# Expert gate and up products as three products of split parts, with one split per expert on GpSimd

## The edit

The gate and up product of a block becomes three float32r products for each of the eight row tiles: x low by w high, x high by w high, x high by w low. ScalarE writes x high out of PSUM and VectorE x low. GpSimd splits the gate and up pages of each expert once, the high part into one of two sets (XHIGH), the low part over the weights themselves. TensorE now waits for the count of experts split. One set of high parts lies where the ring of weight units was, so the first four units of the next stage are loaded after the last gate product. The block loads move from GpSimd's queue to ScalarE's. The down product stays as it was.

```diff
+        with ExitStack() as third:
+            third.enter_context(nc.sbuf_tensor("experts_skip", [P, 21 * S], f32r))
+            XLOW = third.enter_context(nc.sbuf_tensor("experts_lo", [P, 18 * S], f32r))
+            XHIGH = third.enter_context(nc.sbuf_tensor("experts_hi", [P, 10 * S], f32r))
...
-            emptied[use_x[b]], emptied[use_g[b]] = (xT_ready, b + 1), (up_ready, b + 1)
+            emptied[use_x[b]], emptied[use_g[b]] = (xTlo_ready, b + 1), (up_ready, b + 1)
...
-        XT = [Wp[12], Bp[6]]
+        XTHI, XTLO = [Wr[12][:, :], Wr[35][:, :]], [Wr[4][:, :], Wr[5][:, :]]
...
+        HI_AT = [6 * S, 0]
...
                     if e == 1:
+                        sp.wait_ge(expert_dma[0], 16)
+                        sp.sem_inc(expert_loaded, 1)
                         sp.wait_ge(mm_done, done(P_ROUTE))
...
                     sp.dma_start(xw[:, (e % XBUF) * XPG * S:(e % XBUF + 1) * XPG * S], w_moe[e]).then_inc(expert_dma[e % XBUF], 16)
-                    if e >= 1:
+                    if e >= 2:
                         sp.wait_ge(expert_dma[(e - 1) % XBUF], 16 * ((e - 1) // XBUF + 1))
                         sp.sem_inc(expert_loaded, 1)
+                sp.wait_ge(blocks_done, sp.value_load(R("ends_i")[0:1, N_EXP - 3:N_EXP - 2].bitcast(i32), min_val=1, max_val=NBLK + 1))
...
-                if u == U_IN2 + RING:
+                if u == U_IN2:
                     experts()
+                    sp.wait_ge(mm_done, done(use_g[NBLK - 1]))
...
+            def split_expert(e):
+
+                pool.wait_ge(expert_loaded, e + 1)
+                for p in range(4):
+                    at_lo, at_hi = ((e % XBUF) * XPG + p) * S, HI_AT[e % 2] + p * S
+                    hi, w = XHIGH[:, at_hi:at_hi + S], xw[:, at_lo:at_lo + S]
+                    pool.tensor_copy(hi, w).then_inc(expert_hi, 1)
+                    pool.wait_ge(expert_hi, 4 * e + p + 1)
+                    lo = pool.tensor_tensor(XLOW[:, at_lo:at_lo + S], w, hi.bitcast(f32), ALU.subtract)
+                lo.then_inc(expert_split, 1)
+            split_expert(0)
...
-            for b in range(NBLK):
-                if b >= 2:
-                    pool.wait_ge(mm_done, done(use_x[b - 2]))
-                pool.dma_start(XB[b % 2], x_slots[b * P:(b + 1) * P, :]).then_inc(block_loaded[b % 2], 16)
+            for e in range(1, N_EXP):
+                split_expert(e)
...
-                pe.wait_ge(expert_loaded, pe.value_load(R("wait_i")[0:1, b:b + 1].bitcast(i32), min_val=1, max_val=N_EXP))
-                pe.wait_ge(xT_ready, b + 1)
+                his[b] = pe.value_load(R("hi_i")[0:1, b:b + 1].bitcast(i32), min_val=HI_AT[1], max_val=HI_AT[0])
+                pe.wait_ge(expert_split, pe.value_load(R("wait_i")[0:1, b:b + 1].bitcast(i32), min_val=1, max_val=N_EXP))
+                pe.wait_ge(xTlo_ready, b + 1)
                 ps = slot(use_g[b])
                 for k in range(NT):
-                    mm = pe.matmul(ps[:, 0:HALF], XT[b % 2][:, k * P:(k + 1) * P], xw[:, bass.ds(pages[b] + k * HALF, HALF)],
-                                   start=(k == 0), stop=(k == NT - 1))
+                    xhi, xlo = XTHI[b % 2][:, k * P:(k + 1) * P], XTLO[b % 2][:, k * P:(k + 1) * P]
+                    whi, wlo = XHIGH[:, bass.ds(his[b] + k * HALF, HALF)], XLOW[:, bass.ds(pages[b] + k * HALF, HALF)]
+                    pe.matmul(ps[:, 0:HALF], xlo, whi, start=(k == 0), stop=False)
+                    pe.matmul(ps[:, 0:HALF], xhi, whi, start=False, stop=False)
+                    mm = pe.matmul(ps[:, 0:HALF], xhi, wlo, start=False, stop=(k == NT - 1))
                 mm.then_inc(mm_done, 1)
...
-                act.activation(XT[b % 2], PS[bank(use_x[b])][:, :], ACT.Copy).then_inc(xT_ready, 1)
+                act.activation(XTHI[b % 2], PS[bank(use_x[b])][:, :], ACT.Copy).then_inc(xT_ready, 1)
+                if b + 2 < NBLK:
+                    act.dma_start(XB[b % 2], x_slots[(b + 2) * P:(b + 3) * P, :]).then_inc(block_loaded[b % 2], 16)
...
+            ts(R("fq"), R("fe"), 0.5, -0.25, ALU.mult, ALU.add)
...
+            link(dve.tensor_copy(R("hi_i").bitcast(i32), R("fq")))
...
+            def block_xlo(b):
+                dve.wait_ge(xT_ready, b + 1)
+                if b >= 2:
+                    dve.wait_ge(mm_done, done(use_g[b - 2]))
+                dve.tensor_tensor(XTLO[b % 2], PS[bank(use_x[b])][:, :], XTHI[b % 2].bitcast(f32), ALU.subtract).then_inc(xTlo_ready, 1)
...
-            for t in range(1, NBLK + 2):
-                for lag, stage in ((1, block_up), (2, block_y), (1, block_hT)):
+            for t in range(NBLK + 2):
+                for lag, stage in ((0, block_xlo), (1, block_up), (2, block_y), (1, block_hT)):
```

More of the change, by code:

```diff
@@ L84, in build @@
             Wr = [second.enter_context(nc.sbuf_tensor(f"work_part{t}", [P, S], f32r)) for t in range(37 + RING)]
+        with ExitStack() as third:
+            third.enter_context(nc.sbuf_tensor("experts_skip", [P, 21 * S], f32r))
+            XLOW = third.enter_context(nc.sbuf_tensor("experts_lo", [P, 18 * S], f32r))
+            XHIGH = third.enter_context(nc.sbuf_tensor("experts_hi", [P, 10 * S], f32r))
+        with ExitStack() as fourth:
+            fourth.enter_context(nc.sbuf_tensor("pages_skip", [P, 21 * S], f32))
+            xw = fourth.enter_context(nc.sbuf_tensor("pages", [P, 18 * S], f32))
         hT = sb("hT", [P, NT, S])
@@ L132, in build @@
         expert_loaded, blocks_done = sem("expert_loaded"), sem("blocks_done")
+        expert_hi, expert_split, xTlo_ready = sem("expert_hi"), sem("expert_split"), sem("xTlo_ready")
         block_loaded = [sem(f"block_loaded{i}") for i in range(2)]
@@ L453, in build @@
               "p1i": (1040, 8), "p2i": (1048, 8), "wait_i": (1056, NBLK), "page_i": (1088, NBLK), "ends_i": (1120, 16),
-              "tot": (1152, 128), "base": (1280, 144), "cmp": (1424, 16 * NBLK), "ntok": (1936, 16)}
+              "tot": (1152, 128), "base": (1280, 144), "cmp": (1424, 16 * NBLK), "ntok": (1936, 16), "hi_i": (1952, NBLK)}
         routing = W[:, 8:10, :].rearrange("p a b -> p (a b)")
@@ L466, in build @@
         HAT = [Wp[1][:, 0:F_EXP], Wp[1][:, F_EXP:2 * F_EXP]]
-        YB = [Wp[2], Wp[3], Wp[4]]
+        YB = [Wp[2], Wp[3], Wp[6]]
         LOGIT = Wp[22][0:20, :]
-        xw = W[:, 13:13 + XBUF * XPG, :].rearrange("p a b -> p (a b)")
+        HI_AT = [6 * S, 0]
         YG = [Wp[13 + i] for i in range(2 * NT)]
@@ L886, in _ @@
             pe.wait_ge(dispatch_ready, 1)
-            pages = {}
+            pages, his = {}, {}
             def block_x(b):
@@ L1294, in _ @@
             act.wait_ge(x_scattered, 16 * 2 * NT)
+            for b in range(2):
+                act.dma_start(XB[b], x_slots[b * P:(b + 1) * P, :]).then_inc(block_loaded[b], 16)
             def block_xT(b):
@@ L1868, in _ @@
             link(dve.tensor_copy(R("wait_i").bitcast(i32), R("fq")))
+            ts(R("fq"), R("fe"), 0.5, -0.25, ALU.mult, ALU.add)
+            ts(R("fq"), R("fq"), MAGIC, None, ALU.add)
+            ts(R("fq"), R("fq"), MAGIC, None, ALU.subtract)
+            stt(R("fq"), R("fq"), -2.0, R("fe"), ALU.mult, ALU.add)
+            ts(R("fq"), R("fq"), float(HI_AT[1] - HI_AT[0]), float(HI_AT[0]), ALU.mult, ALU.add)
+            link(dve.tensor_copy(R("hi_i").bitcast(i32), R("fq")))
             ts(R("fq"), R("fe"), 1.0 / XBUF, -1.0 / XBUF, ALU.mult, ALU.add)
```

## The program it belongs to

```python
g_weight, g_idx = lax.top_k(softmax(xf @ w_group + b_group), 1)        # one of 4 groups
e_val, e_idx = lax.top_k(e_logits_of_that_group, 2)                    # two of its 4 experts
...
gate = jnp.einsum('nd,edf->nef', xf, w_gate)      # 16 experts, 1024 -> 256
up   = jnp.einsum('nd,edf->nef', xf, w_up)
act  = jax.nn.silu(gate) * up * combine[:, :, None]
out  = jnp.einsum('nef,efd->nd', act, w_down)     # 256 -> 1024
```

## Baseline

| | before |
|---|---|
| time, median of 3 runs | 2521.1 us |
| profiled execution, its own time | 2511.18 us |
| its span in the trace | 2509.4 us |
| TensorE busy (PE) | 2378.3 us, 95% |
| VectorE busy (DVE) | 1123.6 us, 45% |
| GpSimd busy (POOL) | 751.0 us, 30% |
| ScalarE busy (ACT) | 574.0 us, 23% |
| share of the chain of waits on TensorE | 91% |

### Profiler output for the unedited kernel

One profiled execution on the slowest core, in us unless ns is written; L12 is line 12 of the kernel. 1 busy time (PEld: TensorE's weight loads), 2 busy tenths in 40 slices (PEclk: granted clock), 3 DMA queues, 4 the chain that ended last, 5 costly groups with the idle time before them and its releaser, 6 DMA issues.

```text
span 2509.4 us, 27827 instructions
## 1 busy us (share of the span) xinstructions
PE 2378.3 (95%) x11094; PEld 1758.5 (70%) x11094; DVE 1123.6 (45%) x1827; ACT 574.0 (23%) x778; POOL 751.0 (30%) x481
## 2 busy tenths in 40 slices
PE   7999999998998499999699999899999999999996
PEld 6888799997885244444444336868888888888885
DVE  7995444445423011111576867554443233133144
ACT  3100265676622011111121003312111011011011
POOL 2332534344420300000302772024233323332321
PEclk9999999999999799999899999979999999999998
DMA  4232122222424566832511220001111111111101
GB/s 152 77 117 84 50 71 70 76 79 81 135 76 160 216 270 266 320 143 75 186 53 34 75 76 26 18 18 57 45 47 38 59 49 38 64 44 38 63 26 76
DMA packets 74637, 228.69 MB, mean 91 GB/s; under 512 B 5200, under 2 KB 37072, under 8 KB 69648
## 3 DMA queue, kind: packets, MB, share of 16 engines
q1 hardware_dynamic: 55856, 140.60, 16.3%
q0 software_dynamic: 13040, 61.68, 6.9%
q10 hardware_dynamic: 5616, 24.64, 2.4%
HBM read 173.42 MB, written 53.48 MB: 90 GB/s over the span
## 4 chain that ended last, share of the span: by engine, by line
PE 91%; DVE 3%; issue 2%; DMA 1%; ACT 1%; POOL 1%; SPq 0%; DVEq 0%; POOLq 0%; ACTq 0%
PE ps L736 14%; PE ps L738 14%; PE ps L740 14%; PE ps L902 8%; PE ps L828 7%; PE ps L690 7%; PE ps L918 4%; PE ps L805 4%; PE ps L814 3%; PE ps L748 2%; PE ps L718 2%; PE ps L995 1%; PE ps L1014 1%; PE ps L893 1%; PE ps L720 1%
## 5 line engine op out<-in xcount | busy, mean ns | idle before, releaser
L736 PE MATMUL ps<-work_part 128*128 128x512 f32 x1568 | 483.9, 390 | 0.8 <-DVE work L2176 0.8
L740 PE MATMUL ps<-work_part 128*128 128x512 f32 x1568 | 482.8, 389 | 0.0
L738 PE MATMUL ps<-work_part 128*128 128x512 f32 x1216 | 374.4, 389 | 0.0
L554 POOL CAST work_part<-ring 128x1024 fp32r<-128x1024 f32 (+2 forms) x116 | 113.3, 977 | 818.5 <-PE ps L740 680.4
L740 PEld LDWEIGHTS ps<-work_part 128*128 128x128 f32 x1568 | 294.4, 188 | 61.3
L736 PEld LDWEIGHTS ps<-work_part 128*128 128x128 f32 x1568 | 293.7, 188 | 62.2 <-DVE work L2176 1.3
L558 POOL TENSOR_TENSOR work_part<-ring,work_part 128x1024 fp32r<-128x1024 f32 (+2 forms) x116 | 266.9, 2301 | 15.5 <-PE ps L1101 6.3
L738 PEld LDWEIGHTS ps<-work_part 128*128 128x128 f32 x1216 | 228.3, 188 | 47.4
L902 PE MATMUL ps<-work 128*128 x496 | 219.1, 595 | 1.1 <-SPq L499 0.7
L828 PE MATMUL ps<-work,hT 128*128 128x64 f32 x1600 | 195.8, 273 | 2.6 <-ACT hT L1221 2.1
L828 PEld LDWEIGHTS ps<-work,hT 128*128 128x128 f32 x1600 | 189.9, 193 | 4.6 <-ACT hT L1221 2.4
(11 more groups left out here) (338 smaller groups left out, 3208.7 us busy)
## 6 DMA issues: line engine op xcount, KB each, us to landing
work<-w_moe SPq DMA_DIRECT2D x16, 3072.0 KB, 11.2
ring<-w_up_units SPq DMA_DIRECT2D x44, 512.0 KB, 3.3
ring<-w_in_units SPq DMA_DIRECT2D x42, 512.0 KB, 3.4
x_slots<-hT SPq DMA_DIRECT2D x31, 512.0 KB, 3.5
work<-x_slots POOLq DMA_DIRECT2D x31, 512.0 KB, 4.2
y_slots<-work ACTq DMA_DIRECT2D x31, 512.0 KB, 2.6
ring<-w_down_units SPq DMA_DIRECT2D x24, 384.0 KB, 3.1
s_turns<-work ACTq DMA_DIRECT2D x8, 1024.0 KB, 4.0
```

The costliest lines, as they stand in the source:

```text
L554: pool.tensor_copy(WHI[n % 2][:, 0:cols], w).then_inc(whi_ready, 1)
L736: pe.matmul(ps[:, c], whi[:, w], hi[k][:, c], start=(k == 0), stop=False)
L738: pe.matmul(ps[:, c], whi[:, w], lo[k][:, c], start=False, stop=False)
L740: mm = pe.matmul(ps[:, c], wlo[:, w], hi[k][:, c], start=False, stop=(k == len(hi) - 1))
```

## Expected

TensorE was taken to bound the expert stage, now waiting for GpSimd's splits. Waits 132 + clock 36 + routing 1 - products 53 = +116 us, giving 2637 us, range 2575 to 2705.

## On the chip

The kernel now needs 4.5% more time.

| | before | after |
|---|---|---|
| time, median | 2522.2 us (4 runs) | 2631.6 us (4 runs, 2630.9 to 2637.1) |
| ratio to before | | 1.045, 95% interval 1.042 to 1.048 |
| profiled execution, its own time | 2511.2 us | 2631.8 us |
| span in its trace | 2509.4 us | 2629.9 us |
| first gate product to last down product | 850.65 to 1208.17: 357.5 us | 857.34 to 1318.7: 461.4 us |

The change made the kernel 109.5 us slower (difference of the medians). The page of the kernel after; in it L927 to L929 are the three gate and up products, L624 and L626 GpSimd's split.

The account below looks back on a forecast made before the run.

Parts of the forecast that it names:

- The three products save 1.7 us a block, 53 us.: Expert stage on TensorE: 24 split products take 5.4 us against 7.13, saving 1.7 us in each of 31 blocks, 53 us.
- ScalarE's block loads and VectorE's extra subtraction have time to spare.: Expert stage: ScalarE's loads and VectorE's extra subtraction have a block of slack; no cost was put on them.
- The split of expert e begins behind the last down product of expert e-2: Expert stage: GpSimd's split, near 13.7 us, starts that late; 13 us lost for an expert of one block, 3 for two.
- Of the fourteen splits that TensorE waits for, nine stand behind an expert of one block and five behind one of two, 132 us.: Expert stage waits: nine times 13 us plus five times 3 us, 132 us.
- The clock costs 4 us at each of nine stalls, 36 us.: TensorE in the expert stage: after about 14 us idle the clock comes back late, 4 us for each of nine stalls.
- Routing adds about 1 us.: Routing: six extra operations add about 1 us.
- The strongest way to the other side: Expert stage: most splits hide, the clock holds, 53 us outweigh the waits, about 2490 us; faster by over 1% given 0.06.

## Afterwards

### Why the prediction was right, and which of its terms were off

Forecast was 2637 us, 116 us above the kernel before; measured were 2631.6 us, 109.5 us above. **The main cause is that GpSimd's split of an expert (13.7 us) starts only when the last down product of the expert two before is done, at a point where TensorE has 1.1 us of work left: TensorE waited 14 times, 115.9 us in sum.** The same splits, released when the last gate product of that expert is done, take the kernel to 2541.7 us, and without the splits it takes 2491.7 us.

Step by step:

- *The three products save 1.7 us a block, 53 us.* Right in kind, too large. The pitch of undisturbed blocks fell from 11.40 to 9.99 us, by 1.41 us, and over the stage about 41 us were saved (357.5 us before, less the 316 that are left of 461.4 without waits and slow clock). The forecast took 7.13 us for the old product from a block behind a short wait and up to the end of its last matmul, which overlaps the down product, and 5.4 us for the new one from matmuls in a row, start to start. Measured alike, from the first gate product's start to that of the down product, it is 6.86 us before and 5.54 us after.
- *ScalarE's block loads and VectorE's extra subtraction have time to spare.* Right: a gate product waited for the subtraction once, 0.9 us, ahead of the first block.
- *The split of expert e begins behind the last down product of expert e-2, and TensorE then waits nearly its length behind an expert of one block and a little behind one of two.* Right. Forecast: 13 us lost for one block and 3 for two. Measured waits: 13.24 and 3.37 us. A split of one page instead of four shortened the long wait by 10.2 us, just as much as the split.
- *Of the fourteen splits that TensorE waits for, nine stand behind an expert of one block and five behind one of two, 132 us.* The count was off: seven and seven, 115.9 us of waiting. The forecast had 18 blocks for the first thirteen experts and so eight experts of one block, which is right; but one of the eight is expert 0, behind which no late split is waited for, and of the two experts behind the thirteen one was guessed to have one block, while both had two.
- *The clock costs 4 us at each of nine stalls, 36 us.* The mechanism was right, the size was not, and the sum came near by luck: it was 29.4 us over 14 gate products. The seven behind long waits lost 1.6 to 2.8 us each, 16.7 us in all; five behind short waits, for which the forecast had nothing, lost 8.9 us; the first two blocks, behind no late split, lost 3.8 us. Keeping TensorE busy with transposes in the seven long waits took the kernel from 2631.6 to 2618.9 us. The Trainium skill, page "TensorE: Matmul & The Clock Gate", section "What's actually happening", says that the array runs at half rate unless recent activity releases it; in this stage the traces agree, with a granted clock of 0.86 with the waits, 0.96 with the long ones filled and 1.00 before the change. In a stretch of the second block (last section) they do not: TensorE was busy 20.00 of 20 us at a granted clock of 0.50, and there the measurement decides.
- *Routing adds about 1 us.* This step failed: it was 6.7 us, the first gate product began at 857.3 us and not at 850.65. The new operations take 1.3 us; 4.7 us of the rest came from three VectorE operations that stood until a GpSimd split instruction ended. The forecast had no term for the split of expert 0, which runs on GpSimd beside the routing on VectorE. With that split moved behind the scatters the bias addition took 0.33 us and not 2.43, and the first scatter went out 5.9 us earlier.
- *The strongest way to the other side, that most splits hide and the clock holds, 2490 us.* It did not come, but its end is real: with no splits to wait for the kernel took 2491.7 us.

The sum as measured: 115.9 us of waits + 29.4 of clock + 6.7 of routing - 41.4 of products = 110.6 us, less 1.3 us by which the kernel after had caught up when the next stage's products began = 109.3 us, against 109.5 between the medians. The errors of the terms (12 us on the products' side, 16 on the waits, 7 on the clock, 6 on the routing) largely cancelled: that the forecast came within 6 us is luck in part.

The two profiled executions differ by 120.5 us and not by 109.5. The remaining 11 us lie far behind the change, in a stretch whose code is the same: see below.

### What to carry to other kernels

Work that is given to an idle engine can cost its whole length when its start is tied to an event late in the consumer's order. Ask first what releases it and how much the consumer still has to do then; here the set of high parts that a split writes was free when the last gate product of the expert two before was done, while the signal waited for that expert's last down product, which in a block without waits ends 13.4 us later (1230.5 to 1243.9 us). Using that was worth 90 us of 109.5, though the kernel was still 22 us slower than the one before on the same chip (2541.7 against 2519.7 us). Average load says nothing of it: GpSimd was waiting for 158 us in the very stage that waited for GpSimd. A double buffer whose pitch follows the data (one or two blocks per expert) must be reckoned for the smallest count, and what is put beside a chain of small VectorE operations must be checked for operations that stand still while GpSimd runs.

### What the runs showed of the hardware

VectorE operations on two tensors in SBUF stood still while GpSimd ran a subtraction or a cast on SBUF: 0.33 became 2.43 us, 0.19 became 2.31 and 0.68 us, each ending within 0.2 us of the GpSimd instruction. A VectorE reduction of one input that ran during a cast kept its 0.19 us. The Trainium skill, page "SBUF — State Buffer", section "SBUF: two separate sides", describes a port pair that a GpSimd operation that reads SBUF or a VectorE operation with two SBUF inputs holds for its whole length, while the other waits. The traces agree: with GpSimd idle in that stretch the times were 0.33 and 0.19 us.

Whether a wait of 3.0 to 3.4 us brings TensorE to half clock varied: in the kernel with one page split, a gate product behind 3.06 us of waiting began at full clock, and one behind 3.04 us at half; in the changed kernel two of the seven short waits were followed by a gate product of 5.7 us, the other five by one of 7.2 to 8.3 us.

In the second transformer block the clock stayed low for longer after than before, in the same code and with TensorE busy throughout. Busy time by stretch, before:

```profile
1640.00:1660.00 20.00, 20.00 (x97) 12.00 (x97) 7.61 (x14) 2.65 (x4) 3.39 (x2) 0.54 0.00 0
1660.00:1680.00 20.00, 20.00 (x137) 14.56 (x135) 11.29 (x11) 5.83 (x7) 3.58 (x2) 1.00 0.17 53
```

and after, the same work 110.6 us later:

```profile
1750.60:1770.60 20.00, 20.00 (x92) 11.89 (x91) 7.60 (x14) 2.65 (x4) 3.38 (x2) 0.50 0.00 1
1770.60:1790.60 20.00, 20.00 (x92) 12.16 (x88) 7.41 (x7) 3.44 (x4) 1.04 (x1) 0.50 0.07 26
```

In the profiled execution before, the clock rose 23 us into a row of small float32 matmuls (at 1657.7 us), in the one after only with the next large products, 49 us in (at 1793.8 us). That is the 11 us between the profiles. The times of the kernel before lie between 2508.5 and 2525.6 us, and its profiled execution, 2511.2 us, is at the fast end. The profiled executions of the five variants all lost 10.6 to 12.0 us against it in the same stretch, and in the 22 runs of the kernel before that stand beside them the mean granted clock was 0.971 to 0.973 at 2509 to 2513 us and 0.967 to 0.970 at 2518 to 2526 us. So the clock of this stretch is the likely cause of that spread, but no run varied it. A difference of two profiles can hold such a part, so the account above was set against the medians.
